# A transformer block on one core: where the 48 odd rows are multiplied in the down projection and in the first stage, and when operands are made

**Trace summary.** The page is one execution under the profiler, slowest core; times in us unless marked ns, Lnnn a source line. Parts: engine busy times, 40 slices in busy tenths (PEclk is TensorE's granted clock), DMA queues, the critical chain, the costliest instruction groups (busy, mean ns, idle before and its releaser), DMA issues.

```text
span 1735.4 us, 26359 instructions
## 1 busy us (share of the span) xinstructions
PE 1602.7 (92%) x10609; PEld 1369.6 (79%) x10609; DVE 727.5 (42%) x1305; ACT 569.2 (33%) x1123; POOL 209.0 (12%) x313
## 2 busy tenths in 40 slices
PE   4999998898999998979979999999999979989994
PEld 4989996565666655558879999999999968778783
DVE  7424105655555444446622323322222324364644
ACT  2246214533565434331122222222222223243330
POOL 2100001103400374302100000000000000010101
PEclk9999998998999999989989999999999989999997
DMA  7212012011100575522221111111111044353530
GB/s 246 87 37 78 28 47 77 4 49 46 35 1 2 201 231 195 195 97 85 81 79 49 36 48 48 36 48 48 47 38 48 24 147 144 109 187 122 176 120 27
DMA packets 91170, 147.74 MB, mean 85 GB/s; under 512 B 6346, under 2 KB 63048, under 8 KB 91048
## 3 DMA queue, kind: packets, MB, share of 16 engines
q1 hardware_dynamic: 75242, 92.84, 16.8%
q0 software_dynamic: 15408, 52.30, 8.8%
q10 hardware_dynamic: 432, 1.37, 0.2%
HBM read 130.76 MB, written 15.72 MB: 84 GB/s over the span
## 4 chain that ended last, share of the span: by engine, by line
PE 66%; DVE 5%; issue 2%; ACT 2%; DMA 1%; POOL 0%; SPq 0%; DVEq 0%; ACTq 0%; POOLq 0%
PE ps L208 17%; PE ps L210 16%; PE ps L209 16%; PE ps L1252 4%; PE ps L1593 3%; PE ps L1572 2%; PE ps L1289 2%; PE ps L1619 2%; PE ps L1266 2%; DVE sst_m L1735 1%; DVE d_lo L2235 1%; DVE y L306 1%; DVE y L308 1%; DVE wo_lo L1854 1%; ACT pastT L1669 0%
## 5 line engine op out<-in xcount | busy, mean ns | idle before, releaser
L210 PE MATMUL ps<-h1T_hi,f_lo 128*128 128x358 f32 (+1 forms) x1056 | 344.4, 326 | 0.0
L209 PE MATMUL ps<-h1T_lo,f_hi 128*128 128x358 f32 (+1 forms) x1056 | 344.2, 326 | 0.0
L208 PE MATMUL ps<-h1T_hi,f_hi 128*128 128x358 f32 (+1 forms) x1056 | 343.2, 325 | 0.0
L208 PEld LDWEIGHTS ps<-h1T_hi,f_hi 128*128 128x128 f32 x1056 | 199.3, 189 | 0.0
L210 PEld LDWEIGHTS ps<-h1T_hi,f_lo 128*128 128x128 f32 x1056 | 199.3, 189 | 0.0
L209 PEld LDWEIGHTS ps<-h1T_lo,f_hi 128*128 128x128 f32 x1056 | 199.0, 188 | 0.0
L208 PE MATMUL ps<-d_hi,g_hi 128*128 128x512 f32 x396 | 159.0, 401 | 19.1 <-DVE d_lo L2235 16.3
L209 PE MATMUL ps<-d_lo,g_hi 128*128 128x512 f32 x396 | 157.9, 399 | 0.0
L210 PE MATMUL ps<-d_hi,g_lo 128*128 128x512 f32 x396 | 157.8, 398 | 0.0
L208 PE MATMUL ps<-w_hi,hT_hi 128*128 128x256 f32 (+2 forms) x504 | 140.7, 279 | 0.0
L209 PE MATMUL ps<-w_lo,hT_hi 128*128 128x256 f32 (+2 forms) x504 | 140.3, 278 | 0.0
(11 more groups left out here) (299 smaller groups left out, 2705.7 us busy)
## 6 DMA issues: line engine op xcount, KB each, us to landing
d_raw<-in_w_down SPq DMA_DIRECT2D x66, 512.0 KB, 3.5
f_raw<-in_w_ffn_in SPq DMA_DIRECT2D x88, 256.0 KB, 3.1
w_raw<-in_w_in SPq DMA_DIRECT2D x6, 1024.0 KB, 5.2
xs<-in_x_prompt SPq DMA_DIRECT2D x8, 512.0 KB, 4.6
h_res<-xs POOLq DMA_DIRECT2D x8, 512.0 KB, 4.2
wo_raw<-in_w_o SPq DMA_DIRECT2D x2, 2048.0 KB, 8.6
hr<-h_res SPq DMA_DIRECT2D x8, 512.0 KB, 3.5
h_res<-hr POOLq DMA_DIRECT2D x8, 512.0 KB, 3.0
```

The lines of the kernel that those rows point to most:

```text
L208: nc.tensor.matmul(out, ah, bh, start=start, stop=False)
L209: nc.tensor.matmul(out, ah, bl, start=False, stop=False)
L210: return nc.tensor.matmul(out, al, bh, start=False, stop=stop)
```

**Timings so far.**

| What | Before |
|---|---|
| Time, median of 3 runs | 1736.86 us (1734.32 to 1738.82) |
| Time of the profiled execution | 1737.23 us |
| Its span | 1735.4 us |
| TensorE busy | 1602.7 us (92%) |
| VectorE busy | 727.5 us (42%) |
| ScalarE busy | 569.2 us (33%) |
| First stage, 0 to 20 us: TensorE busy, DMA engines busy | 2.67 us, 0.94 |
| TensorE busy from 20 to 40 us, from 40 to 60 us | 14.63 us, 20.00 us |
| Granted TensorE clock, 1400 to 1440 us and 1440 to 1480 us | 0.83, 1.00 |
| One matmul of the down projection in the chain of waits, at 1418 us and at 1424 us | 0.43 us, 0.23 us |
| VectorE in the down projection, one instruction: `d_lo`, `g_lo` (256 columns) | 1.22 us, 0.42 us |
| ... sum L2214, norm L306 and L308 | 1.21, 1.24, 1.29 us |
| ... statistics L294 and L295 | 0.69, 0.68 us |
| Start of the last VectorE norm instruction; issue of the last store | 1722.62 us; 1723.93 us |

**Task.**

```python
h = layer_norm(concatenate([meta, x_prompt]), ln_emb_g, ln_emb_b)   # and hs = layer_norm(x_sample, ...)
z = h @ w_in                                                        # first stage; 1024 x 2224
...
h1 = layer_norm(ALPHA * h + mix, ln1_g, ln1_b)
a, up = split(h1 @ w_ffn_in, [2816], axis=-1)
conv = conv_b + sum(conv_w[j] * ext[:, j:j + T] for j in range(3))  # ext: conv state, then a
ffn = (silu(conv) * up) @ w_down                                    # 2816 x 1024
h = layer_norm(ALPHA * h1 + ffn, ln2_g, ln2_b)
y_prompt = h[:, 16:]        # the meta rows are dropped; y_sample keeps all 32 decode rows
```

**Change tried.** Down projection: tile 0 leaves the third group. Its 32 decode rows are multiplied without a split, in float32, during the 22 steps of the second group: four matmuls of 256 output columns, each with 32 rows of `gT` as weights, written to four 32-partition strips of one PSUM bank. The meta rows are no longer multiplied. The operands of step 0 are loaded and split during the last chunk of the stage before, into memory that is free then, and the first PSUM pair of the group is one that the stage before does not use. The sums of a group wait tile by tile, the bank pairs rotate over the groups, and the last two steps are done tile by tile. The transposes of `newT` are spread over six steps.

First stage: tile 0 comes last. The norm weights are loaded as one row each and spread over the partitions by four matmuls with a row of ones and four ScalarE copies; before, each was read 128 times by DMA. A group of products of the previous tile comes before and one after the transposes of a tile. The first slabs are loaded and split earlier.

```diff
+        AB_TILES = list(range(1, NT)) + [0]
+        grow = [at(f"grow{i}", [1, D], O_DECAY + 4352 + 4096 * i) for i in range(2)]
+        ones = at("ones", [1, P], O_DECAY + 1024)
...
+            load_w(sp, 0)
             load_x(sp, 1)
-            load_w(sp, 0)
+            load_w(sp, 1)
             load_x(sp, 2)
-            load_w(sp, 1)
             load_x(sp, 3)
+            sp.dma_start(consts[:, P:C_N], ins["c_f32"][:, P:C_N]).then_inc(const_loaded, 16)
...
+            for j in range(NT):
+                n = rows(AB_TILES[j])
+                if j == 2:
+                    w_lo_dve(dve, 1)
+                dve.wait_ge(x_loaded[j % XS], x_count(j))
+                norm_stats(j, n, xs[j % XS][0:n, :]).then_inc(stats_done, 1)
+                if j >= 1:
+                    low_half(j - 1)
+                if j in (1, 6):
+                    w_lo_dve(dve, {1: 0, 6: 2}[j])
+                if j == 0:
+                    dve.wait_ge(gain_ready, 4)
+                dve.wait_ge(rstd_done, j + 1)
+                norm_apply(j, n, xs[j % XS][0:n, :]).then_inc(h_ready, 1)
...
+            pe.wait_ge(gain_loaded, 48)
+            pe.wait_ge(memset_done, 1)
+            for t in range(2):
+                for h in range(2):
+                    nc.tensor.matmul(ps[:, 2 + 2 * t + h, :], ones[0:1, :], grow[t][0:1, 512 * h:512 * h + 512],
+                                     start=True, stop=True).then_inc(gain_spread, 1)
             g = 0
-            for i in range(NT):
-                pe.wait_ge(h_ready, i + 1)
+            for j, i in enumerate(AB_TILES):
+                if j >= 1:
+                    pe.wait_ge(lo_done, 2 * j)
+                    if j == 1:
+                        pe.wait_ge(gain_ready, 4)
+                    mm_group(pe, g)
+                pe.wait_ge(h_ready, j + 1)
                 for h in range(2):
-                    if i >= 1:
-                        pe.wait_ge(lo_done, 2 * (i - 1) + h + 1)
                     for k in range(4):
                         last = nc.tensor.transpose(ps[:, h, P * k:P * k + rows(i)],
-                                                   xs[i % XS][0:rows(i), P * (4 * h + k):P * (4 * h + k) + P],
+                                                   xs[j % XS][0:rows(i), P * (4 * h + k):P * (4 * h + k) + P],
                                                    ident[0:rows(i), 0:rows(i)])
                     last.then_inc(turned, 1)
-                if i >= 2:
-                    for _ in range(2):
-                        mm_group(pe, g)
-                        g += 1
+                if j >= 1:
+                    mm_group(pe, g + 1)
+                    g += 2
...
+            for t, name in zip(grow, ("ln_emb_g", "ln_emb_b")):
+                act.dma_start(t[:, :], ins[name].rearrange("(a d) -> a d", a=1)).then_inc(gain_loaded, 16)
+            act.dma_start(ident, ins["c_f32"][:, 0:P]).then_inc(gain_loaded, 16)
+            for t, gain in enumerate((lng, lnb)):
+                for h in range(2):
+                    act.wait_ge(gain_spread, 2 * t + h + 1)
+                    nc.scalar.activation(gain[:, 512 * h:512 * h + 512], ps[:, 2 + 2 * t + h, :], ACT.Copy).then_inc(gain_ready, 1)
...
+            for m in range(2):
+                load_d(sp, m)
...
+                    act.wait_ge(f_split, 2 * FC)
+                    step_high(act, 0)
...
-        H_GROUPS = ((1, 2, 3), (4, 5, 6), (7, 8, 0))
+        H_GROUPS = ((1, 2, 3), (4, 5, 6), (7, 8))
+        PAIRS = ((3, 0, 1), (2, 3, 0), (1, 2))
+        DEC_BANK, TURN_BANK = 2, 3
...
+        h_tiles = [1, 2, 3, 0, 4, 5, 6, 7, 8]
+        FIRST_SUM = (0, 3, 7)
...
+        def step_high(act, m):
+            g, k = h_steps[m]
+            act.wait_ge(d_loaded[m % RAW], 16 * (m // RAW + 1))
+            c, n = step_cols(g)
+            nc.scalar.activation(g_hi[m % SPL][:, 0:n], gT[:, k, c:c + n], ACT.Copy)
+            nc.scalar.activation(d_hi[m % SPL][:, :], d_raw[m % RAW][:, :], ACT.Copy).then_inc(d_high, 1)
+
+        def step_low(dve, m):
+            g, k = h_steps[m]
+            dve.wait_ge(d_high, m + 1)
+            c, n = step_cols(g)
+            nc.vector.tensor_tensor(g_lo[m % SPL][:, 0:n], gT[:, k, c:c + n], g_hi[m % SPL][:, 0:n].bitcast(F32), sub)
+            nc.vector.tensor_tensor(d_lo[m % SPL][:, :], d_raw[m % RAW][:, :], d_hi[m % SPL][:, :].bitcast(F32),
+                                    sub).then_inc(d_split, 1)
...
+            def decode_sum(j):
+                for q in range(4):
+                    last = nc.vector.tensor_copy(yd[:, 256 * q:256 * q + 256], ps[NS * q:NS * q + NS, DEC_BANK, 0:256])
+                dve_settle(last)
+                x = y[j % 6][0:NS, :]
+                return nc.vector.scalar_tensor_tensor(out=x, in0=x, scalar=ALPHA, in1=yd[:, :], op0=mult, op1=add)
+
+            def group_sums(g):
+                tiles = ([] if g != 1 else [None]) + list(PAIRS[g])
+                for t, pair in enumerate(tiles):
+                    j = FIRST_SUM[g] + t
+                    if t == len(tiles) - 1:
+                        dve.wait_ge(d_used, FC * (g + 1))
+                    else:
+                        dve.wait_ge(tile_done, (0, 2)[g] + t + 1)
+                    load_wait(j)
+                    last = decode_sum(j) if pair is None else tile_sum(j, 2 * pair)
+                    last.then_inc(y_summed, 1)
...
+        def pe_h(pe):
+            def tile(m, t):
+                g, k = h_steps[m]
+                b = 2 * PAIRS[g][t]
+                for h in range(2):
+                    last = mm3(ps[:, b + h, :], [x[m % SPL][:, P * t:P * t + P] for x in (g_hi, g_lo)],
+                               [x[m % SPL][:, 512 * h:512 * h + 512] for x in (d_hi, d_lo)], k == 0, k == FC - 1)
+                    if m == NK - 1 and t == 1 and h == 0:
+                        last.then_inc(tile_done, 1)
+                return last
...
+            def decode(m):
+                k = h_steps[m][1]
+                for q in range(4):
+                    last = nc.tensor.matmul(ps[NS * q:NS * q + NS, DEC_BANK, 0:256], gT[:, k, 0:NS],
+                                            d_raw[m % RAW][:, 256 * q:256 * q + 256], start=k == 0, stop=k == FC - 1)
+                return last
...
+                if g == 1 and k == FC - 1:
+                    decode(m).then_inc(tile_done, 1)
+                for t in range(len(H_GROUPS[g])):
+                    if m == 0 and t == 1:
+                        pe.wait_ge(ext_ready, FC)
+                    if m == 0 and t == 2:
+                        pe.wait_ge(g_done, FC)
+                    if g == 1 and k == 0 and t >= 1:
+                        pe.wait_ge(y_summed, t)
+                    if g == 2 and k == 0:
+                        pe.wait_ge(y_summed, 4 + t)
+                        pe.wait_ge(new_out, 6)
+                    last = tile(m, t)
+                    if g < 2 and k == FC - 1 and t < 2:
+                        last.then_inc(tile_done, 1)
+                if g == 1 and k == 0:
+                    pe.wait_ge(y_summed, 3)
+                if g == 1 and k < FC - 1:
+                    last = decode(m)
+                last.then_inc(d_used, 1)
+                j = m - FC
+                if 0 <= j < 6:
+                    if j == 0:
+                        pe.wait_ge(new_kept, FC)
+                    else:
+                        pe.wait_ge(new_out, j)
+                    for c in range(4 * j, min(4 * j + 4, FC)):
+                        last = nc.tensor.transpose(ps[0:18, TURN_BANK, P * (c % 4):P * (c % 4) + P], newT[:, c, :], ident)
+                    last.then_inc(new_turned, 1)
+            for t in range(2):
+                for m in (NK - 2, NK - 1):
+                    pe.wait_ge(d_split, m + 1)
+                    last = tile(m, t)
+                last.then_inc(tile_done, 1)
```

More of the change, by code:

```diff
@@ L405, in products, with rstd @@
                                            op0=ALU.mult, op1=ALU.mult).then_inc(decayed, 1)
-        def rstd(pool, i):
-            pool.wait_ge(stats_done, i + 1)
-            norm_rstd(i, rows(i)).then_inc(rstd_done, 1)
+        def rstd(pool, j):
+            pool.wait_ge(stats_done, j + 1)
+            norm_rstd(j, rows(AB_TILES[j])).then_inc(rstd_done, 1)
         def pool_ab(pool):
+            nc.gpsimd.memset(ones[:, :], 1.0).then_inc(memset_done, 1)
             pool_settle(nc.gpsimd.memset(mhalf[:, :], -0.5))
-            nc.gpsimd.memset(v_t[:, 0, :], 0.0).then_inc(v_zeroed, 1)
-            nc.gpsimd.memset(zt[:, 0, :], 0.0).then_inc(v_zeroed, 1)
-            for i in range(NT):
+            nc.gpsimd.memset(v_t[:, 0, :], 0.0).then_inc(memset_done, 1)
+            nc.gpsimd.memset(zt[:, 0, :], 0.0).then_inc(memset_done, 1)
+            for j, i in enumerate(AB_TILES):
                 n = rows(i)
-                x = xs[i % XS][0:n, :]
-                if i == 0:
+                x = xs[j % XS][0:n, :]
+                if j == 0:
                     rstd(pool, 0)
```

(158 more changed lines are left out.)

136 lines of the change are left out of this document (55 added, 81 removed).

**Forecast.** The prediction took TensorE to bound the down projection; decode rows -21, early operands -13.5, stalls -1, tail -2 and first stage -5 sum to -42.5 us from 1736.9, forecast 1695 us, range 1686 to 1707.

**After the run.** The edit saved 1.7% of the run time.

The changed kernel takes 1708.36 us (median of 8 runs, 1706.72 to 1710.29) against 1737.85 us before (8 runs beside it): ratio 0.9832, 95% interval 0.9822 to 0.9843. It is 29.5 us faster; the forecast was 42 us, with a range of 1686 to 1707 us. The profiled execution took 1708.84 us, its span is 1707.0 us.

A forecast was written before the change was run, and what follows sets the result against it.

The forecast's parts named there:

- 21 us for the decode rows: Down projection: dropping the third tile saves 30.8 us, strips in 22 steps add 9.5 us; net -21 us.
- 2 us at the end: Tail of the down projection: two tiles left instead of three and the last two steps regrouped, -2 us.
- 30.8 us for the dropped tile: Down projection: in 22 of 66 steps the third tile, six matmuls or 1.40 us, is dropped, 30.8 us less.
- 9.5 us for the strips: Down projection: four 256-column matmuls per step run side by side, about 0.43 us together; 22 steps add 9.5 us.
- The gap before the first product: Down projection start: the 10.5 us wait and about 3 us from slow first fourteen matmuls disappear, net -13.5 us.
- 7 to 8 us of VectorE stalls in the third group: Down projection, last group: VectorE's sums, statistics, norms and splits stall steps 4 to 7 by 7 to 8 us; net -1 us.
- 5 us for the first stage: First stage: first product can start near 18 us instead of 27.29, but VectorE holds back the next tiles, -5 us.
- The rival, strips one after another: Down projection: strips cost 38 us, decode change +7 us, time ends near 1735 us; chance of within 0.3% 0.02.

**Why the kernel got faster, and why by less than predicted.**

**The main cause of the 29.5 us lies in the down projection alone:** with the first stage put back as it was, the kernel took 1707.84 us and had the same ratio to the kernel before, 0.9832. Two things make it. Taking the decode rows out of the third group shortens its 22 steps from 4.20 to 2.80 us, 30.8 us, and the strips give back 16.6 us (15.8 us were saved when 21 of the 22 rounds were left out, 1692.60 us): about 14 us net. Splitting the first operands early is worth 12.4 us (1720.77 us with them late again). The rest is the shorter end, 2.4 us, and 1.2 us less of stalls.

By the steps of the two traces these terms are 30.8 - 16.7 + 13.1 + 1.2 + 2.4 = 30.8 us. That is what the down projection became shorter, from where TensorE was free for it (1405.13 us before, 1407.56 us now) to the end of the span: 330.3 us against 299.4 us. The 2.4 us by which it began later in the profiled execution lie in stages that were not changed.

The forecast was 1695 us, 42.5 us less than before: 21 us for the decode rows (30.8 less, 9.5 more), 13.5 us for the early operands, 1 us of stalls, 2 us at the end and 5 us in the first stage. Point by point:

- *30.8 us for the dropped tile:* right; the undisturbed steps of the third group last 2.80 us.
- *9.5 us for the strips, 0.43 us a round, from the attention stage:* this is the largest term that was mis-sized. Adding the strips cost 0.76 us a step (4.96 instead of 4.20 us), 16.6 us in all. That the strips run side by side was right: a second round directly behind the first costs 0.45 us, while three float32 matmuls of 256 columns at full width, one after another, take 1.29 us in the kernel before (378.75 to 380.04 us), 0.43 us each. The Trainium skill, "TensorEngine Tiling (Array Packing)", section "Tiling Modes", lists four independent tiles of 128 rows and 32 columns; the trace agrees, with 0.45 us for four such matmuls. But where single rounds stand between float32r products, each pays 0.31 us more: 0.09 us before it, 0.11 us on the first product behind it, and 0.11 us in between, where the full-width weights are loaded only as the product starts (1546.44 us) and not one product ahead. The rows of the attention stage had ten strip matmuls in a row and could not show this. The parts before and behind don't need strips: a single float32 matmul with 16 rows and all 128 output partitions (a gate product) pays 0.10 us before and 0.10 us behind. What makes the part in between, and which property of a matmul brings the part before, stays open.
- *The gap before the first product, 13.5 us with the slow matmuls behind it:* right; 13.1 us by the traces (10.5 us of wait, and 4.21 instead of 6.83 us for step 0), and 12.4 us came back when the operands were made late again.
- *7 to 8 us of VectorE stalls in the third group, about 1 us less than before:* the mechanism was right and the size too small: steps 3 to 8 last 10.7 us too long. That the net came out at 1.2 us is luck, since what the kernel before lost was too small as well: counted were 8.6 us of waits, but its steps were 14.9 us too long, 11.1 of them in the second group around the `newT` transposes and the sums; the changed kernel loses 13.7 us, 2.9 of them there beside the strips. The stalls are avoidable: with statistics and norms in every fourth step the kernel took 1697.69 us, and the stretch from the start of the third group to its last product shrank from 71.66 to 62.45 us.
- *5 us for the first stage:* wrong. The first product starts 3.7 us earlier instead of about 9, and by the gate products nothing is left: 107.49 us against 107.27. I took the norm weights as ready when the statistics were. In fact the four spreading matmuls wait for the DMA of the identity until 6.60 us and then take 1.70 us each, so the last copy ends at 14.43 us and the first norm starts at 14.46 us instead of near 7. With the weights read by DMA instead and the new tile order kept, the first product came at 18.75 us and the kernel took 1702.35 us. The 3.7 us go in three parts. TensorE, before, had turned three tiles by the first product, and the changed kernel one; the two others stand between its products, 1.7 us. It waits for a norm of VectorE at 60.30 us, 0.9 us with the product behind. And 18 of the first products are slow instead of 6, 1.2 us. This last part isn't the change's: with the old first stage put back they were 18 too, and the gate products began at 108.47 us.
- *2 us at the end:* about right; from the start of the last product of the high parts to the end of the span it is 23.3 us instead of 25.7.
- *The rival, strips one after another with 38 us:* not so; but the truth, 16.6 us, lay between it and my 9.5.

The two mis-sized terms, 7 us for the strips and 5 us for the first stage, are 12 of the 13 us by which the forecast was too low.

**What to carry to other kernels.**

A price taken from a stage where an instruction form runs in long rows holds only for long rows: where it is to stand alone between others, add what the change to it and back costs, here 0.31 us on 0.45, times the number of changes.

Work that is shortened on TensorE shortens the time in which VectorE must do what it owes per step: compare both again for the new step length, and spread debts (norms here) over as many steps as there are.

A load saved by making the data on chip helps only if the chain that makes them is shorter than the load: here 1 MB of DMA delayed the first rows by 2.1 us, and the matmuls and copies that replaced it took 7.8 us (6.60 to 14.43 us).

**What the runs showed of the hardware that was not expected.**

A float32 matmul between float32r ones can have an entry and an exit price even when all operands are there: 0.32 us from the last product to the strips instead of 0.23, and 0.34 us from the first product behind to the next. A lone float32 matmul with all 128 output partitions, near 112 us, has both as well (0.26 us instead of 0.16, twice); float32 transposes of 128 rows have the second alone. Four strips that take 0.45 us behind others hold up full-width products for 0.56 us.

The four spreading matmuls (512 columns, one row of weights) took 1.70 us each, while eight strips of 512 columns, two after another on each of four strips, took 1.83 us in all in the attention stage of the kernel before. All that TensorE did up to 27.5 us took about twice as long as later: the eight transposes of a tile 1.97 us at 17.12 us and 1.04 us at 28.26 us, a product 0.21 us and then 0.11 us. The granted clock reads 1.00 in these stretches, so the view doesn't show why. If the spreading matmuls were slow in the same way, half of their 1.70 us is the early start; no run has them later.

Kernels with the same code up to the third group arrived at the down projection at 1407.56 us (the changed kernel) and 1403.20 us (the one with the norms apart). TensorE waits 2.4 us for ScalarE near 118 us in both, and the stretches differ behind it. Views of TensorE by windows, first the changed kernel, columns: window, its length, busy us (instructions), granted clock, DMA share, GB/s:

```profile
110.00:120.00 10.00, 7.62 (x42) 0.99 0.00 0
120.00:130.00 10.00, 10.00 (x37) 0.67 0.00 0
```

then the kernel with the norms apart:

```profile
110.00:120.00 10.00, 7.62 (x40) 1.00 0.00 0
120.00:130.00 10.00, 10.00 (x54) 1.00 0.01 2
```

The same code at the same place got a granted clock of 0.67 (a mix of 2.4 and 1.2 GHz) in one execution and 1.00 in the other. The last gate product starts at 138.0 us in the one and at 134.4 us in the other, 3.6 us apart, where the first gate product was 0.6 us apart (107.5 and 106.9 us). Differences of 2 to 4 us before the changed stretch are therefore not the change's, and theories that differ by less are better told apart by the steps of the stretch than by the time.
